# More slots and more places for the context's gathered rows, a moved GELU and a changed order on VectorE in a fused transformer layer

## What was changed

The ring has 8 slots instead of 6; the two new ones are rows 13 and 14 of the shared room, which nothing else used in this stretch. DVE's part of a head has nine places for rows instead of six, with other counts: 67 rows in each of heads 0 to 2 and 34 in head 3, 235 in all. The first convolution tap and the other two are now calculated ahead of `arguments(1)` and `weights(1)`. The GELU runs in head 1, after ScalarE's square root. At the start of the PEER stage no row is taken ahead of the residual or ahead of the first choice; the 21 that are left all follow the choice.

```diff
-    BESIDE = ((17, 10, 7, 6, 9, 15), (17, 10, 7, 6, 9, 15), (16, 9, 7, 6, 9, 14), (17, 10, 7))
-    GELU_HEAD = 2
+    BESIDE = ((16, 7, 7, 4, 4, 3, 7, 4, 15), (16, 7, 7, 4, 4, 3, 7, 13, 6), (16, 7, 7, 4, 4, 3, 7, 4, 15),
+              (16, 7, 7, 4))
+    GELU_HEAD = 1
...
-                    if h == GELU_HEAD:
-                        context_gelu()
                     exps(0)
                     evict("cg", u, toks("cg"))
                     divide(0)
...
                     nc.scalar.activation(den[:, 1, :], den[:, 0, :], ACT.Sqrt).then_inc(rooted, 1)
+                    if h == GELU_HEAD:
+                        context_gelu()
                     evict_next("q")
                     evict_next("v")
...
+                    beside(h, 3)
                     combine(0)
-                    arguments(1)
-                    weights(1)
...
                         dve.drain()
-                    beside(h, 3)
+                    beside(h, 4)
+                    arguments(1)
+                    weights(1)
+                    beside(h, 5)
                     chain(1)
-                    beside(h, 4)
+                    beside(h, 6)
                     dve.wait_ge(jobs_done, job_done(h, "bg"))
...
+                    beside(h, 7)
                     combine(1)
...
-                    beside(h, 5)
+                    beside(h, 8)
...
-    BESIDE_MIX, BESIDE_QUERY = 16, 7
+    BESIDE_MIX, BESIDE_QUERY = 0, 0
...
-            cx = {"ring": rows[:, 4:10], "slots": 6, "spare": [rows[:, r] for r in (0, 1, 2, 3, 10, 11, 12)],
+            cx = {"ring": [rows[:, r] for r in (4, 5, 6, 7, 8, 9, 13, 14)], "slots": 8, "spare": [rows[:, r] for r in (0, 1, 2, 3, 10, 11, 12)],
...
-                 "rows_in": [ctx.enter_context(nc.semaphore(f"c_rows_in{j}")) for j in range(6)],
+                 "rows_in": [ctx.enter_context(nc.semaphore(f"c_rows_in{j}")) for j in range(8)],
```

More of the change, by code:

```diff
@@ L996, in _ @@
                     nc.gpsimd.indirect_dma_start(
-                        out=ring[:, k % RS, :], out_offset=None, in_=t["uv_rows"],
+                        out=ring[k % RS], out_offset=None, in_=t["uv_rows"],
                         in_offset=bass.IndirectOffsetOnAxis(ap=s["cexpert"][:, side, pick:pick + 1], axis=0),
@@ L1174, in context @@
                         dve.wait_ge(c_rows_in[k % RS], 16 * (k // RS + 1))
-                        row = ring[:, k % RS, :]
+                        row = ring[k % RS]
                         if k < PICKS:
@@ L1420, in _ @@
                     nc.gpsimd.indirect_dma_start(
-                        out=c_ring[:, k % C_SLOTS, :], out_offset=None, in_=t["uv_rows"],
+                        out=c_ring[k % C_SLOTS], out_offset=None, in_=t["uv_rows"],
                         in_offset=bass.IndirectOffsetOnAxis(ap=cx["v_expert"][:, k - PICKS:k - PICKS + 1], axis=0),
@@ L1686, in context @@
                         dve.wait_ge(c_rows_in[k % C_SLOTS], 16 * (k // C_SLOTS + 1))
-                        nc.vector.scalar_tensor_tensor(out=acc[1][:], in0=c_ring[:, k % C_SLOTS, :],
+                        nc.vector.scalar_tensor_tensor(out=acc[1][:], in0=c_ring[k % C_SLOTS],
                                                        scalar=c_wt[:, k - PICKS:k - PICKS + 1],
```

## What the kernel has to compute

```python
# per grid row of the latent, and per mLSTM head (4 heads of 128)
u = cg * xg;  conv_out = bg * conv3(u)
h = (h_f + flip(h_b));  h = h * rsqrt(mean(h*h)) * g_head * sigmoid(og)
x = x + ga1 * (concat(conv_out, h) @ w_out)
h2 = rms_norm(x, g_norm2) * (1 + sc2) + sh2
...
q = (h2 @ wq);  s1, s2 = q1 @ k1, q2 @ k2
e, vs = top16 of the sums of top16(s1) and top16(s2)
a = einsum('td,thkd->thk', h2, u_tab[e])          # dot products with rows of u
w = softmax(vs) * gelu(a)
x = x + ga2 * einsum('thk,thkd->td', w, v_tab[e]) # sum of weighted rows of v
```

## Where the time went without the edit

| what | us |
|---|---|
| median of three executions | 3599.26 (3594.08 to 3601.49) |
| the profiled execution / its span | 3597.29 / 3595.5 |
| TensorE (PE) busy | 2992.0 (83%) |
| DVE busy | 2539.2 (71%) |
| dot products with the context's rows of u (L1177): busy, mean of one | 152.7, 1.224 |
| idle time of DVE ahead of those, released by a DMA | 36.6, 34 times |
| sums of the context's rows of v in the mixer (L1181): busy, mean of one | 122.4, 1.288 |
| granted TensorE clock, mean | 0.935 |

### Profiler output for the unedited kernel

How to read it: one execution, slowest core, us unless ns; L and a number is a source line. 1 busy time by engine, 2 the same in 40 slices (tenths; PEclk the granted TensorE clock), 3 DMA queues, 4 the chain that set the end, 5 groups by cost and what they waited for, 6 DMA issues and landing times.

```text
span 3595.5 us, 33409 instructions
## 1 busy us (share of the span) xinstructions
PE 2992.0 (83%) x10068; PEld 1519.9 (42%) x10068; DVE 2539.2 (71%) x6056; ACT 911.7 (25%) x2291; POOL 1532.8 (43%) x1301
## 2 busy tenths in 40 slices
PE   5985988895488888898888898888988888988887
PEld 4753444442244434443443444344434434443343
DVE  3457775884766777777777767777777776677765
ACT  1211111011122322322232223223322322232222
POOL 0003554442444444444444444444444444444443
PEclk8987989897799999999999999999999999999999
DMA  8554776676999999999999999999999999999998
GB/s 347 179 162 176 255 267 237 244 287 229 367 419 412 408 420 419 412 401 416 407 411 420 419 412 406 420 413 407 403 412 420 415 419 412 412 401 420 419 412 340
DMA packets 227809, 1317.53 MB, mean 366 GB/s; under 512 B 24688, under 2 KB 44592, under 8 KB 95024
## 3 DMA queue, kind: packets, MB, share of 16 engines
q0 software_dynamic: 184320, 1208.04, 83.0%
q1 hardware_dynamic: 43312, 107.36, 8.2%
HBM read 1305.29 MB, written 10.01 MB: 366 GB/s over the span
## 4 chain that ended last, share of the span: by engine, by line
DVE 31%; PE 20%; DMA 17%; issue 3%; ACT 3%; DVEq 2%; POOL 0%; POOLq 0%
PE acc L1504 15%; DMA room<-in_uv,expert 15%; DVE room L1742 14%; PE mix L1470 3%; PE ps_q L1448 2%; DVE wt L1655 2%; ACT gelu L1561 2%; DMA room<-in_uv,room 2%; DVE work L1639 1%; DVE work L1635 1%; DVE picked L1642 1%; DVE ind L1603 1%; DVE ind L1596 1%; DVE work L1597 1%; DVE pos L1623 1%
## 5 line engine op out<-in xcount | busy, mean ns | idle before, releaser
L1504 PE MATMUL acc<-room,diag 128*128 128x512 f32 x4096 | 1939.1, 622 | 391.5 <-ACT diag L1567 391.4
L1434 POOL DMA_INDIRECT room<-in_uv,expert x1024 | 1243.5, 1214 | 1382.1 <-PE acc L1504 1194.6
L1742 DVE CUSTOM_DVE_ANT_0 room<-room,h 128x1024 f32<-128x1024 f32 x1024 | 1229.7, 1221 | 356.2 <-DMA room<-in_uv,expert 354.2
L1504 PEld LDWEIGHTS acc<-room,diag 128*128 128x128 f32 x4096 | 781.0, 198 | 1450.9 <-issue 1450.1
L1567 ACT ACTIVATE diag<-ident,wt 128x128 f32<-128x128 f32 x1024 | 377.4, 397 | 508.3 <-PE acc L1504 399.0
L1561 ACT ACTIVATE gelu<-dot 128x2 f32<-128x2 f32 x512 | 104.4, 204 | 1196.5 <-DVE dot L1742 1195.2
L1008 PE MATMUL region<-hT_then_w_out,w 128*128 128x512 f32 x800 | 368.0, 621 | 44.2 <-DVE seen L1195 43.6
L996 POOL DMA_INDIRECT room<-in_uv,cexpert x223 | 252.7, 1133 | 243.1 <-DVE acc L1181 121.8
L1655 DVE SCALAR_TENSOR_TENSOR wt<-gelu,rz,ex 128x2 f32<-128x2 f32 x512 | 113.4, 221 | 273.9 <-ACT gelu L1561 273.9
L1008 PEld LDWEIGHTS region<-hT_then_w_out,w 128*128 128x128 f32 x800 | 158.5, 201 | 245.5 <-issue 245.5
L1448 PEld LDWEIGHTS ps_q<-h2T,wq 128*128 128x128 f32 x2048 | 240.2, 193 | 31.2 <-issue 31.2
(11 more groups left out here) (301 smaller groups left out, 2005.9 us busy)
## 6 DMA issues: line engine op xcount, KB each, us to landing
w<-in_w_in SPq DMA_DIRECT2D x49, 512.0 KB, 4.7
room<-in_w_ada SPq DMA_DIRECT2D x12, 2048.0 KB, 17.5
room<-in_uv,expert POOLq DMA_INDIRECT x1024, 11.3
room<-in_wq SPq DMA_DIRECT2D x8, 1024.0 KB, 7.2
wq<-in_wq SPq DMA_DIRECT2D x1, 7168.0 KB, 45.9
xt<-in_x SPq DMA_DIRECT2D x9, 512.0 KB, 19.3
out_y<-x SPq DMA_DIRECT2D x9, 512.0 KB, 8.2
room<-in_w_out SPq DMA_DIRECT2D x2, 2048.0 KB, 11.5
```

The source lines that it names most:

```text
L1434: nc.gpsimd.indirect_dma_start(out=uv[:, k % RING, :], out_offset=None, in_=t["uv"], in_offset=bass.IndirectOffsetOnAxis(ap=expert[:, h % ...
L1504: last = nc.tensor.matmul(acc[i % 2][:, a * BANK:(a + 1) * BANK], diag[:, k % DIAG, :], uv[:, k % RING, D + a * BANK:D + (a + 1) * BANK], ...
L1742: last = nc.vector.tensor_tensor_reduce(out=uv[:, k % RING, 0:D], in0=uv[:, k % RING, 0:D], in1=h2[:], scale=1.0, scalar=0.0, op0=ALU.mult ...
```

## On the chip

Change in run time: -0.22%.

The kernel after took 3588.02 us in the median of nine executions (3583.38 to 3596.01), the kernel before 3595.54 us on the same occasions (nine executions, 3592.99 to 3601.49). The ratio is 0.9978 with a 95% interval of 0.9969 to 0.9986: faster by 0.22%, 7.5 us, where 25 us were forecast, and outside the range of 3558 to 3588. The profiled execution of after took 3596.01 us, the slowest of its nine, with a span of 3594.3 us; so positions in the two traces are compared, not the spans.

A forecast was written before the change was run, and what follows sets the result against it. The mixer and the start of PEER, ahead of the tile loop, were taken to move the end one for one. Terms -19 + 4 + 2 - 12 = -25 us gave 3574 us, range 3558 to 3588.

The forecast's parts named there:

- What bounds the kernel where the change acts: Mixer and start of PEER lie in front of the tile loop, so their gains move the end one for one.
- The GELU's stall: Head 2 of the mixer: DVE waits 23.15 us for the GELU, PE stands 24.23 us; the early GELU removes this.
- Head 2 as a whole: Mixer: stall gone, DVE-bound 131 us remain, six rows add 8, places ahead of waits return 2; 156 to 137 us.
- Heads 0 and 1: Mixer: three rows more each, 8 us of DVE work, partly offset by less idling for gathers; 4 us more.
- opposite case: Mixer and PEER start: DVE limits all heads, late PSUM reads stall PE, weights' loads delay; about 3608 us, slower 0.03.
- The rival, too much work for DVE: Mixer, in the opposite case: DVE limits all heads, 12 moved rows (16 us) fall on the path; no separate chance.
- The moved convolution: Head 3 of the mixer: the convolution now precedes the second direction's arguments, 2 us more.
- The slots: Heads 0 and 1: DVE's 36.6 us idle for gathers should shrink with eight slots; no size of its own.
- The start of the second stage: PEER: residual no longer behind 16 rows, choice over near 908, 21 rows end at 937 instead of 949.2; 12 less.
- the opposite case's other fear: Start of PEER: the weights' loads delay the first query by the 12 us that the start gains.

## Looking back

### Why the prediction was wrong

The forecast was 3574 us, 25 us less than before. Measured were 3588.02 us against 3595.54, 7.5 us less: the direction was right and the size was not. The terms of the forecast were -19 us for head 2 of the mixer (a head is one of its four passes over the latent's tiles), +4 for heads 0 and 1 together, +2 for head 3, and -12 for the start of the second stage, PEER.

**The main cause.** The change put eight of the context's rows in each of heads 0 to 2, and four in head 3, between steps of VectorE (DVE) after which a region of PSUM comes free, and TensorE stood waiting for that region. TensorE's waits ahead of the decay rows (the four small matmuls that spread `decay` for the second direction) rose from 5.3 to 16.2 us in all, and those ahead of the next head's k projection from 0 to 14.6. With these rows alone taken behind `weights(1)`, DVE's last step there, and the same 235 rows in the mixer, the waits were 5.6 and 0 us, the mixer lasted 533.1 us instead of 557.9 (551.0 in another execution), and the kernel took 3570.33 us, ratio 0.9927 (0.9902 to 0.9952), inside the range that was forecast. Head 2 then lasted 140.0 us, three more than the 137 of the forecast, and heads 0 and 1 together 1.4 us more than before.

**What bounds the kernel where the change acts: right.** The mixer and the start of the second stage lie ahead of the tile loop, and what happens there moves the end. The loop began 5.3 us earlier in the profiled execution and the median fell by 7.5.

**The GELU's stall, 24 us of TensorE in head 2: right.** DVE had waited 23.15 us for ScalarE's GELU and TensorE 24.23 us for DVE. In the kernel after TensorE waits 2.58 us there. With the GELU put back to head 2, and the six rows of v that needed it earlier left to the second stage, the 24.23 us came back, head 2 was 20.5 us longer and the kernel took 3618.59 us.

**Head 2 as a whole, -19 us to 137: this is the step that failed.** The forecast took what was left of the head, 131 us, as a stretch in which DVE "runs almost without a break", added 8 us for six rows more and let "places ahead of its waits" give 2 back. Measured were 146.9 us, -9.3. DVE was in fact busy for 107.4 of those 131 us before. After, it was busy for 114.9 of the 145.6 us from its first row of v to its last product: the six rows cost 7.5 us, near the 8 that were forecast, but its idle time rose from 23.5 to 30.6 us instead of falling by 2. With the eight rows moved the stretch was 138.7 us, with DVE busy for the same 115.1.

**Heads 0 and 1, +4 us together: the same step failed there.** They came out at +16.3 in the profiled execution (155.1 and 149.3 us from 147.5 and 140.6), and +11.4 in another execution of the same mixer. The argument counted what a row costs DVE, and not what it holds up: four rows (4.7 us in heads 0 and 1) were put ahead of `combine(0)`, after which the region for the decay rows is freed, and the convolution (3.5 us) and four rows more between that and `arguments(1)`, which frees the region for the next head's k. TensorE's jobs use two regions in turn, and each late read stopped it. The forecast named late reads of PSUM in its opposite case only, and gave them no price in the sum.

**The rival, too much work for DVE: refuted as the main cause, but real in head 0.** With the eight rows moved, DVE was busy for 412.3 us in the mixer, against 410.2 in the kernel after, and the mixer was 18 to 25 us shorter. With three rows fewer in each of heads 0 to 2 and the order as after, head 1 still lasted 150.9 us, and the waits ahead of the decay rows and k stayed at 3.6 to 5.5 us. Head 0, however, fell from 155.1 to 146.1 us, 9 us for three rows: TensorE's wait for that head's last product on DVE went from 8.5 to 1.5. The kernel took 3594.21 us, as the nine rows cost 12.4 us at the start of the second stage.

**The moved convolution, in head 3 +2 us: near in size (+3.1), but by luck.** The convolution ahead of `arguments(1)` is no cost: in the kernel where only the rows moved, head 3 lasted 103.6 us as before. The 3.1 us were the four rows ahead of `combine(0)`. With the whole old order put back instead, convolution behind, the kernel took 3581.03 us, 11 us more than with the rows alone moved; its mixer was 7.9 us longer, and 6.6 of these are TensorE's waits, ahead of the next head's q, for the region of bg, which DVE frees when it multiplies bg with the convolution's result.

**A second, smaller wait that the forecast lacked.** Head 1 takes 13 rows ahead of `combine(1)` so that all 128 dot products are done for the GELU. TensorE waits 6.25 us for the region that `combine(1)` reads, ahead of the next head's v (4.06 in another execution of the same mixer), and 7.17 us in the kernel with the rows moved. The rows are placed there for the early GELU; whether the wait could be avoided was not tried.

**The slots: the direction right, the size folded into +4 us.** With six slots and all else as after the kernel took 3601.46 us, ratio 1.0005 (0.9995 to 1.0015) against 0.9978: about 10 us. Without them the change would have brought nothing that can be measured.

**The start of the second stage, -12 us: right in size, 13.8 measured, for a reason that holds in part.** The residual was to start at 881 us, the first choice of experts to be over near 908 and the rows to end at 937; from a mixer that ended 8.4 us later, they came at 887.59, 914.9 and 943.85. The forecast laid stress on the 16 rows that had stood ahead of the residual. With 16 and 5 of the rows put back ahead of the residual and the choice the first tile's copy came no later (78.7 us behind the mixer, against 80.4), and the second choice 4.3 us later; the other 10.5 of the 14.8 us gained by that mark came with the 12 rows that had moved to the mixer. That kernel took 3593.26 us, ratio 0.9985 (0.9974 to 0.9997), which the noise does not part from after's. Of the opposite case's other fear, that the weights' load would delay the first query, the trace shows only the harmless half: TensorE waited 9.0 us for that load, but ahead of the second query, and the first choice did not wait for it.

**TensorE's clock is not what the waits cost.** In after the 32 matmuls of k took 16.95 us right behind a wait of 4.57 us, and the 32 of bg, with no wait ahead, 13.90 us; the granted clock was 0.83 in the stretch 388 to 405 us and 1.00 from 406 to 421, that is, part of the first ran at 1.2 GHz and all of the second at 2.4. The Trainium skill, in "TensorE: Matmul & The Clock Gate", section "What's actually happening", says that the throttled state is the default and that activity releases it. The trace agrees so far. But the 3 us do not come with the new waits: with the rows moved, k had no wait ahead of it and 1.40 us ahead of the decay rows, and still took 17.04 us in head 0, at a granted clock of 0.82; before the change it took 16.16. Over the whole mixer TensorE was busy for 470.2 us before, 471.3 after and 472.1 with the rows moved, so the three differ in its waits alone.

### What to carry to other kernels

Before filler work goes into a gap of one engine, look at what that engine's next instruction releases. If it is a PSUM region that the matrix engine waits for, the filler is paid for there, though the engine had room in sum: here 9 to 11 us of rows cost each of heads 0 to 2 some 4 to 9 us. Put filler behind the releases (here behind `weights(1)`, where DVE waited 6.8 to 8.4 us for PE in heads 0 to 2 of after), and put the kernel's own independent work, like the convolution, into the short waits between them. And when a plan gives back a large stall, add up the waits of the bounding engine by what ends them, before and after, and not only the busy time of the engine that does the filling. Before a stretch is called bound by an engine, read its busy time in that stretch: here it was 107 of 131 us.

### What the runs showed of the hardware that was not expected

Two more slots for gathers of 512 KB each, eight instead of six, were worth about 10 us (3601.46 against 3588.02 us, by the ratios 1.0005 and 0.9978), though DVE's idle time for those gathers differed by only 3.3 us between the two pages (28.6 and 25.3). The same mixer lasted 557.9 and 551.0 us in two profiled executions, 4.8 us of it in head 1, where DVE's waits for gathers came to 9.8 and 2.9 us; head 0 agreed to 0.1 us (155.1 and 155.0). A single trace is good for naming a wait, and for its size only to a few us a head.
